# A 32-wide triangular inverse by five products that carry N X instead of eight, with the key gates' scaling on GpSimd

**Profiler page.** One profiled execution on the slowest core, in us unless ns is written; L12 is line 12 of the kernel. 1 busy time (PEld: TensorE's weight loads), 2 busy tenths in 40 slices (PEclk: granted clock), 3 DMA queues, 4 the chain that ended last, 5 costly groups with the idle time before them and its releaser, 6 DMA issues. The chain is left out here.

```text
span 803.8 us, 21681 instructions; the slowest of 8 cores (787.5 to 803.8 us)
## 1 busy us (share of the span) xinstructions
PE 741.5 (92%) x9512; PEld 599.4 (75%) x9512; DVE 389.4 (48%) x644; ACT 283.4 (35%) x604; POOL 100.2 (12%) x167
## 2 busy tenths in 40 slices
PE   3699999999996799999999999997999999989996
PEld 2567687777885689999999899886544467679842
DVE  3666323766014447887888768611370033423231
ACT  5533111223002345666666654422323144500101
POOL 1000244223204110111011101000204000000000
PEclk9679999999997578999999979955799999999999
DMA  8970311000214400000000300001489260029550
GB/s 253 331 215 1 118 35 53 27 27 27 72 60 129 160 2 3 3 5 4 4 4 4 135 2 4 4 2 60 174 233 341 88 278 2 0 71 337 201 204 26
DMA packets 16865, 74.37 MB, mean 93 GB/s; under 512 B 1890, under 2 KB 2274, under 8 KB 14468
## 3 DMA queue, kind: packets, MB, share of 16 engines
q1 hardware_dynamic: 16436, 71.51, 26.4%
q10 hardware_dynamic: 336, 1.47, 0.5%
HBM read 70.98 MB, written 2.00 MB: 91 GB/s over the span
## 5 line engine op out<-in xcount | busy, mean ns | idle before, releaser
L295 PE MATMUL front_banks<-h_hi,in_hi 128*128 128x512 f32 (+1 forms) x288 | 74.5, 367 | 1.9 <-ACT h_hi L555 1.2
L295 PE MATMUL front_banks<-h_hi,in_lo 128*128 128x512 f32 (+1 forms) x288 | 72.7, 361 | 0.0
L295 PE MATMUL front_banks<-h_lo,in_hi 128*128 128x512 f32 (+1 forms) x288 | 71.1, 359 | 0.0
L295 PEld LDWEIGHTS front_banks<-h_hi,in_hi 128*128 128x128 f32 x288 | 48.7, 191 | 13.5 <-ACT h_hi L555 3.3
L295 PEld LDWEIGHTS front_banks<-h_hi,in_lo 128*128 128x128 f32 x288 | 48.5, 191 | 8.7
L295 PEld LDWEIGHTS front_banks<-h_lo,in_hi 128*128 128x128 f32 x288 | 47.7, 188 | 8.8 <-issue 0.6
L450 DVE COPY rk<-front_banks 128x1280 f32<-128x1280 f32 x10 | 14.9, 1492 | 74.9 <-PE front_banks L295 74.9
L501 POOL TENSOR_TENSOR in_lo<-in_raw,in_hi 128x1024 fp32r<-128x1024 f32 x10 | 23.9, 2389 | 167.0 <-ACT in_hi L544 167.0
L1982 PE MATMUL gb_ps<-h_own,rk 128*128 128x128 f32 (+1 forms) x352 | 39.7, 275 | 1.1 <-PEq L2144 1.1
L1982 PEld LDWEIGHTS gb_ps<-h_own,rk 128*128 128x128 f32 x352 | 39.5, 191 | 1.4 <-issue 1.4
L972 ACT ACTIVATE th<-aside_ps,half_bias 128x128 f32<-128x128 f32 x104 | 29.7, 374 | 30.4 <-PE aside_ps L747 29.4
(11 more groups left out here) (305 smaller groups left out, 1507.1 us busy)
## 6 DMA issues: line engine op xcount, KB each, us to landing
rk<-w_in_dram SPq DMA_DIRECT2D x22, 512.0 KB, 6.3
in_raw<-w_in_dram SPq DMA_DIRECT2D x14, 512.0 KB, 4.1
rk<-w_merge_dram SPq DMA_DIRECT2D x3, 2048.0 KB, 10.0
gate_raw<-w_merge_dram SPq DMA_DIRECT2D x3, 2048.0 KB, 10.7
br_w<-w_merge_dram SPq DMA_DIRECT2D x6, 1024.0 KB, 14.2
x_in<-x_dram SPq DMA_DIRECT2D x10, 512.0 KB, 11.1
kk<-wm_dram SPq DMA_DIRECT2D x4, 1024.0 KB, 13.1
po_w<-w_out_dram SPq DMA_DIRECT2D x1, 4096.0 KB, 13.9
```

The lines of the kernel that those rows point to most:

```text
L295: last = nc.tensor.matmul(in_ps[unit_of(j) % 2][:, a:e], w[:, j % 2, k * P:(k + 1) * P], h[:, k, a:e], start=start, stop=stop)
```

**Starting point.**

| what | value |
|---|---|
| time, median of 3 runs | 804.45 us (803.1 to 889.68) |
| the profiled execution, slowest core (core 0) | 803.8 us |
| spans of the 8 cores in it | 787.5 to 803.8 us |
| PE busy over the span | 741.5 us, 92% |
| DVE, ACT, POOL busy | 389.4 (48%), 283.4 (35%), 100.2 (12%) us |
| recurrence: first `wda`, last `solve` product | 249.2 us, 553.1 us |
| mean granted TensorE clock, core 0 | 0.917 |

**Task.**

```python
def step(S, inp):            # per head, 64 x 64 state, forward and backward over 1024 + 256 tokens
    r_t, w_t, k_t, v_t, kk_t, a_t = inp
    s_kk = einsum('bhvk,bhk->bhv', S, kk_t)
    S = S * w_t - s_kk[..., None] * (kk_t * a_t) + v_t[..., None] * k_t
    y = einsum('bhvk,bhk->bhv', S, r_t) if emit else None
    return S, y
# a = sigmoid(a0 + ad @ a_up);  k_t = k * (1 + (a - 1) * k_a);  w = exp(-exp(...))
```

**Patch.** The product of each level now yields N X itself. `carry[0]` starts as N (GpSimd folds the two 32-column halves of `near` into it); at each level VectorE turns the last product, spreads the part that belongs to the level into `joint[j]`, and one set of 16 products of `joint[j]` with `carry[j]` follows. Five sets replace eight; the last takes X, kept by a mask in `carry[4]`. The four `pairs` copies are gone. ScalarE copies four results per step as before. The multiply of the key gates by the inverse decay (`gains`) goes from VectorE to GpSimd; the keys are written once to `bk` by one multiply of 128 partitions instead of two of 64, and the removals are copied by GpSimd (`again`) to the third slot. Masks are stored once and broadcast in the read. `seen` is cleared by GpSimd. The four engines' order lists are written anew.

```diff
-    K, B, K_AGAIN = range(3)
+    B, K, B_AGAIN = range(3)
+    SPREAD_BEFORE = {0: (3, 0), 4: (0, 2), 1: (4, 0), 2: (1, 1), 3: (2, 1)}
+    level_ps = [low_ps[:], low_ps[:], low_ps[:], high_ps[:, 0], high_ps[:, 0]]
...
-        def joints(self, s, bank, x, done):
+        def carried(self, s, j):
+
+            pe = self.eng
+            wait(pe, f"joint{j}", s + 1)
+            wait(pe, f"carry{j}", s + 1)
+            if j == 0:
+                wait(pe, "carry3", s)
+            if j == 3:
+                wait(pe, "full", s)
...
             for p, c in both:
                 i = c * PAIRS + p
                 for e in range(2):
                     rows = rows_of(e)
-                    last = nc.tensor.matmul(bank[rows, i, :], near[s % 3][e][rows, c, p, :], x[rows, i, :], start=True, stop=True)
-            last.then_inc(S[done], 1)
...
+                    last = nc.tensor.matmul(level_ps[j][rows, i, :], joint[j][rows, i, :], carry[j][rows, i, :], start=True, stop=True)
+            last.then_inc(S[f"carried_mm{j}"], 1)
...
+        def carry(self, s, j):
             act = self.eng
...
+            wait(act, f"turned{j}", s + 1)
+            wait(act, f"carried_mm{j}", s)
+            nc.scalar.activation(carry[j][:], level_ps[j - 1], ACT.Copy).then_inc(S[f"carry{j}"], 1)
...
         def added(self, s):
             dve = self.eng
             wait(dve, "scaled_gains", s + 1)
             wait(dve, "tok_mm", s - 1)
-            for e, slot in enumerate((K_AGAIN, K)):
-                rows = rows_of(e)
-                last = nc.vector.tensor_tensor(bk[s % 2][rows, :, :, slot, :], chunks(seg(rk, slice(T_K, T_K + PAIRS), s))[rows],
-                                               chunks(g_e[:])[rows], ALU.mult)
-            last.then_inc(S["added"], 1)
+            nc.vector.tensor_tensor(bk[s % 2][:, :, :, K, :], chunks(seg(rk, slice(T_K, T_K + PAIRS), s)), chunks(g_e[:]),
+                                    ALU.mult).then_inc(S["added"], 1)
...
+        def joint(self, s, j):
+
             dve = self.eng
...
+            if j:
+                wait(dve, f"carried_mm{j - 1}", s + 1)
+            else:
+                wait(dve, "carry0", s + 1)
+            earlier, by = SPREAD_BEFORE[j]
+            wait(dve, f"joint{earlier}", min(s + by, STEPS))
+            nc.vector.transpose(flat(turned[:]), flat(level_ps[j - 1] if j else carry[0][:])).then_inc(S[f"turned{j}"], 1)
+            wait(dve, f"turned{j}", s + 1)
+            wait(dve, f"carried_mm{j}", s)
+            nc.vector.copy_predicated(joint[j][:].rearrange("p i (b t) -> p i b t", b=2),
+                                      on_groups(keep.m_level[j]).rearrange("p i (b t) -> p i b t", b=2),
+                                      turned[:, :, None, :].broadcast_to([P, GROUPS, 2, HALF])).then_inc(S[f"joint{j}"], 1)
+
+        def kept(self, s):
+
             dve = self.eng
...
+            wait(dve, "carried_mm3", s + 1)
+            wait(dve, "carried_mm4", s)
+            nc.vector.copy_predicated(carry[4][:], on_groups(keep.m_kept), high_ps[:, 0]).then_inc(S["carry4"], 1)
...
+        def gains(self, s):
+            pool = self.eng
+            wait(pool, "key_gates", s + 1)
+            wait(pool, "falls", s + 1)
+            nc.gpsimd.tensor_tensor(g_e[:], g_e[:], inv[:], ALU.mult).then_inc(S["scaled_gains"], 1)
...
+        def again(self, s):
+
+            pool = self.eng
+            wait(pool, "removed", s + 1)
+            wait(pool, "tok_mm", s - 1)
+            nc.gpsimd.tensor_copy(bk[s % 2][:, :, :, B_AGAIN, :], bk[s % 2][:, :, :, B, :]).then_inc(S["again"], 1)
+
+        def fold(self, s):
+
+            pool = self.eng
...
+            for e in range(2):
+                rows = rows_of(e)
+                wait(pool, f"near{e}", s + 1)
+                part = near[s % 3][e][rows].rearrange("p c u t -> p (c u) t")
+                self.link(nc.gpsimd.tensor_tensor(carry[0][rows], part[:, :, 0:HALF], part[:, :, HALF:CHUNK], ALU.add))
+            pool.sem_inc(S["carry0"], 1)
```

More of the change, by code:

```diff
@@ L116, in spread @@
             rows = slice(at, at + n)
-            self.link(self.nc.gpsimd.tensor_copy(dst[rows], self.work[rows, None, rows].broadcast_to([n, GROUPS, n])))
+            self.link(self.nc.gpsimd.tensor_copy(dst[rows], self.work[rows, rows]))
     def near(self):
@@ L138, in level, with kept @@
         self.spread(self.keep.m_level[j], CHUNK)
-    def pairs(self):
+    def kept(self):
         keep, work, link = self.keep, self.work, self.link
-        cut_pairs = work[:].rearrange("p (n two) -> p n two", two=2)
+        half = HALF // 2
+        blocks = work[:].rearrange("p (n h) -> p n h", h=half)
         link(self.nc.gpsimd.memset(work[:], 1.0))
[L144 to L147, removed]
+        self.cut(work[:], -1, [[1, P]], -1)
+        self.cut(blocks, 0, [[-half, P // half], [0, half]], 1)
+        self.cut(blocks, half - 1, [[half, P // half], [0, half]], -1)
+        self.spread(keep.m_kept, HALF)
         link(self.nc.gpsimd.memset(keep.left[:], 0.0))
@@ L342, in norms @@
                         pe.wait_ge(kk_root, n - 1)
-                    nc.tensor.matmul(side_ps[:, n % 2, 0:e - a], keep.head_ones[:, 0, :], sq[:, a:e], start=True, stop=True).then_inc(kk_mm, 1)
+                    nc.tensor.matmul(side_ps[:, n % 2, 0:e - a], keep.head_ones[:], sq[:, a:e], start=True, stop=True).then_inc(kk_mm, 1)
             pe.wait_ge(id_done, 1)
@@ L521, in _ @@
                     masks.near()
-                if 5 <= j <= 8:
-                    masks.level(j - 4)
+                if 5 <= j <= 9:
+                    masks.level(j - 5)
                 if j == 9:
-                    masks.pairs()
+                    masks.kept()
                 if j == 10:
@@ L648, in recurrence @@
     part = lambda name: sb(name, [P, GROUPS, HALF])
[L649 to L652, removed]
+    joint, carry = [sb(f"joint{j}", [P, GROUPS, CHUNK]) for j in LEVELS], [part(f"carry{j}") for j in LEVELS]
+    turned, high_inverse, high_turned = map(part, ("turned", "high_inverse", "high_turned"))
     corner, edge = part("corner"), [part(f"edge{b}") for b in range(2)]
@@ L1182, in pairs @@
             dve = self.eng
-            wait(dve, "near0", s + 1)
-            wait(dve, "near1", s + 1)
-            wait(dve, "low_y1_mm", s)
-            for g in range(4):
-                here = near[s % 3][g // 2][quarter(g), :, :, g % 2 * HALF:(g % 2 + 1) * HALF]
-                last = nc.vector.copy_predicated(pairs[quarter(g)], keep.m_level[0][quarter(g)], here.rearrange("p c u t -> p (c u) t"))
-            last.then_inc(S["pairs"], 1)
-        def spread(self, j, src):
-            return nc.vector.copy_predicated(joint[j][:].rearrange("p i (b t) -> p i b t", b=2),
-                                             keep.m_level[j][:].rearrange("p i (b t) -> p i b t", b=2),
-                                             src[:, :, None, :].broadcast_to([P, GROUPS, 2, HALF]))
@@ L1198, in low_x0, with turned @@
+        def kept(self, s):
             dve = self.eng
[L1199 to L1203 removed]
+            wait(dve, "carried_mm3", s + 1)
+            wait(dve, "carried_mm4", s)
+            nc.vector.copy_predicated(carry[4][:], on_groups(keep.m_kept), high_ps[:, 0]).then_inc(S["carry4"], 1)
+        def turned(self, s):
             dve = self.eng
[L1205 to L1207 removed]
@@ L1304, in totals, with clear @@
             nc.gpsimd.tensor_copy(total[s % 4][:], grown[s % 2][:, :, CHUNK:CHUNK + 1]).then_inc(S["totals"], 1)
+        def again(self, s):
[5 more added lines that the diff above has]
+            pool = self.eng
+            wait(pool, "carried_mm0", s)
+            wait(pool, "totals", s)
+            wait(pool, "back", sum(reverse for _, reverse in STREAMS[:s + 1]))
+            wait(pool, "key_gates", min(s + 2, STEPS))
+            for e in range(2):
[4 more added lines that the diff above has]
+            pool.sem_inc(S["carry0"], 1)
+        def clear(self):
+            pool = self.eng
+            wait(pool, "side_mm", len(SIDE))
+            nc.gpsimd.memset(seen_all[:], 0.0).then_inc(S["seen_clear"], 1)
         def backward(self, s):
@@ L1332, in _ @@
             t = Tensor(pe)
-            for v in range(-5, STEPS):
-                if emits(v + 2) and on(v + 2):
-                    t.seen(v + 2)
+            for v in range(-4, STEPS + 1):
+                if on(v):
+                    t.carried(v, 4)
+                if on(v - 1):
+                    t.from_state(v - 1, 1)
+                if v == -1:
+                    t.side(8)
+                if on(v + 2):
+                    t.scores(v + 2)
+                if on(v - 1):
+                    t.solve(v - 1, 1)
+                if on(v + 1):
+                    t.carried(v + 1, 1)
+                if v == -2:
+                    t.side(4)
+                if on(v):
+                    t.corner(v)
+                if on(v - 1):
+                    t.ends(v - 1, 1)
+                if on(v + 2):
```

(200 more changed lines are left out.)

236 lines of the change are left out of this document (33 added, 203 removed).

**Predicted.** TensorE was taken to bound the recurrence at 18.2 us a step; three sets fewer leave 15.35 us, 37 us over 13 steps, about 30 after 7 off for gaps and ends, hence 774 us, range 760 to 796.

**Effect.** Faster: a run takes 6.6% less time than it did.

The kernel after takes 753.83 us in the median of 5 runs, the kernel before 804.45 us. The ratio leaves out the runs in which the cores of one half of the chip ran at a lower clock; it is 0.9339 with a 95% interval of 0.9259 to 0.942, or 53 us of 804.45. The forecast was 774 us, within 760 to 796, so the kernel is faster than the range allowed.

The account below looks back on a forecast made before the run.

Parts of the forecast that it names:

- TensorE set the pace of the recurrence: Middle of the recurrence: TensorE busy 50.00 of 50 us at full clock, VectorE 40, ScalarE 33; a step takes 18.2 us.
- 37 us less a fifth, 30: Recurrence: three sets removed free 37 us over 13 steps; a fifth off for TensorE's gaps, about 30 us.
- 0.95 us of a step: Each recurrence step: removing one set frees 0.95 us of its 1.1, since neighbouring sets overlap; three free 2.85 us.
- The first and last steps, where chains of waits count, give back less.: Ends of the recurrence: less saving than in the middle; no separate size, included in about 37 - 7 = 30 us.
- the sum: Whole recurrence: 37 us from the sets, less 7, gives about 30 us.
- The gaps that VectorE leaves lower the granted clock in the middle too.: Middle of the recurrence, strongest counter-case: over 20 us a step; six such steps of 13 give about 810 us.
- 13.1 us of work, 85% of the new step: VectorE per recurrence step: from 14.6 us, loses copies, gains and a key multiply, adds about 1.6 us; 13.1 left.
- 15.35 us a step with a fifth of the saving taken off: Recurrence step: 18.2 us less 2.85 leaves 15.35; a fifth of the saving is lost to TensorE gaps.
- 0.7 us of VectorE per step: Recurrence step: VectorE loses the gains multiply, 0.7 us, which GpSimd takes within an estimated 3.5 us a step.

**Why the prediction was right about the sets and too small in its sum.**

What was right: that TensorE set the pace of the recurrence (13 steps of about 18 us), that leaving out three of the eight sets of 16 products is the main cause of the gain, and about what a set is worth in a step. This is the main cause of the measured outcome: with three of the five sets issued twice in the new kernel, nothing else changed, it took 0.9779 of the time of the kernel before instead of 0.9339. The sets alone are worth 0.044, 35 us of 804.45 (33 us by the recurrence alone), of a gain of 53 us. The forecast had them at 37 us less a fifth, 30. A set was forecast at 0.95 us of a step; with eight and with five sets in the new order the first seven steps took 18.4 and 15.9 us on the mean, so it is 0.84 us, and 0.93 in the steps where TensorE had no gap (18.4 to 15.6).

What failed, step by step:

- "The first and last steps, where chains of waits count, give back less." This is the step that failed, and with it the sum, which had no term for the new order. From the first `wda` (the recurrence's first instruction on ScalarE) to the first finished inverse the kernel after was 17.8 us shorter on the slowest core (some 12 us by the medians of the cores), and the last five steps were 20.7 us shorter, more than the seven in the middle (15.5 us). The sets account for part of this only. With eight sets in the new order the recurrence was 18 us shorter than before, by medians of the cores: the start 7.5 us, the last five steps 10.8 and the end behind them 2.3 us shorter, the seven steps in the middle 2.1 us longer. The three sets then gave 4.2 us at the start, 17.5 in the middle and 10.3 in the last five steps: for the sets by themselves the last steps did give back somewhat less, 2.1 us each for 2.5.
- The start has one cause that an experiment shows. The new order spreads eleven products whose weights arrive by DMA. With them bunched in the first three steps as before, the new kernel was about 10 us slower (0.9479 against 0.9339 and 0.9363), TensorE waited 7.8 us for these weights instead of 3.8, and start-to-first-inverse was 58.8 us instead of 50.3.
- "The gaps that VectorE leaves lower the granted clock in the middle too." The forecast took the clock for a risk of the new kernel; it was a cost of the old one. The kernel before spent 46 to 87 us of the recurrence at the lower of TensorE's two levels (0.5, 1.2 GHz), depending on the core, the kernel after 7 to 24 us; from 300 to 400 us it kept full clock with VectorE 90 to 93% busy. This goes with the new order and the work moved along with it, not with the number of sets: with eight sets in the new order the median core had 18 us of low clock, with the three sets all but left out in the old one 74. On core 0 before, TensorE stood still for 1.0 us ahead of a `corner` product of the last step but one, because the transposed inverse wasn't there, and 1.4 us after this hole the clock fell and stayed low for 51 us, past the end of the recurrence; its last two steps took 39.7 us, those of the new kernel 25.1. All eight cores had this hole and lost their clock behind it, for 10 to 51 us. A hole of 1.5 us put at that place in the new kernel brought the low clock back on all eight cores and cost 5.6 to 6.9 us, its own length included. The new kernel's own holes in its last two steps, of up to 0.5 us, did not. How much of the old kernel's end is due to its hole of 1.0 us was not measured by itself. The Trainium skill, TensorE: Matmul & The Clock Gate, section "What's actually happening", says that the throttled state is the default and activity lifts it. The traces agree as to the fall, which came behind a hole here; they do not as to the lift, as half clock went on from 520.6 to 571.8 us on core 0 of the kernel before although TensorE was busy for 19.33 of the 20 us from 520 us on.
- The gain is not additive, which the sum took for granted. With 14 of the 16 products of three sets left out in the old order, where the waits are laid for eight, the middle steps fell from 18.0 to 16.3 us, but the start took 62 to 70 us, much of it at half clock, and the kernel gained only 0.011 (9 us; 16 us by the recurrence alone). The rest of the change (the order, and the work moved between engines), with eight sets, gained 0.022 (18 us). Together they gained 0.066.
- That VectorE would have 13.1 us of work, 85% of the new step, was too low. It is busy 45.13 and 46.69 of 50 us, 90 and 93%. From the fifth step on it holds TensorE up: two copies of the state (`begin`) join, TensorE waits 0.5 us for them in each step and is busy 15.79 of 16.3 us. In the steps before, of 15.1 and 15.6 us, TensorE is busy without a gap, so what made 15.1 into 15.6 stays open. Part of VectorE's time is what GpSimd does meanwhile: the two copies took 0.41 and 0.45 us before and 0.86 and 1.47 us now; two multiplies of 128x512 (into `th` and `ar`) took 0.65 and 0.66 us before and 0.86 us on the mean from 300 to 400 us now, but 0.68 and 0.69 us in steps where nothing of GpSimd's fell beside them, and up to 1.75 us beside its multiply. The forecast of 15.35 us a step with a fifth of the saving taken off, 15.9 us, agrees with the measured mean of the first seven steps, 15.9 us; there is some luck in this, since the set was sized 0.1 us too high and the gaps of TensorE are 0.5 us in three steps of seven and none in the others.
- Moving the multiply of the key gates by the inverse decay to GpSimd was taken for 0.7 us of VectorE per step. With it back on VectorE the steps were 15.8 and 16.1 us instead of 15.6 and 16.3: nothing in sum, as in the steps with the two copies what it saves (0.69 us) is lost in the slowed copy (1.47 instead of 0.83 us). The Trainium skill, GPSIMD Engine Reference, section "Key points", says that GpSimd shares its SBUF interfaces with VectorE and that instructions of VectorE with two SBUF inputs contend; these durations agree. The kernel with it on VectorE was yet 0.017 to 0.02 slower, 14 to 16 us; on five of its eight cores the clock fell at 455 to 459 us, and these took 252 to 259 us for the recurrence, the others 244 to 252 like the kernel after. That is 7 us between the slowest cores, and the rest of the 14 to 16 is not accounted for. That a hole of 0.74 us brought the low clock is argued, not shown: all eight cores had it.

Left open: how the 18 us that are not the sets' divide by cause. By place, 7.5 us are the start's, where the side products alone are worth about 9 to 11 in the kernel after, and 10.8 the last five steps', 8.9 of them the last two, which take 29.8 us with eight sets in the new order and 35 to 40 before. That the clock is most of these 8.9 us is argued from the added hole.

**What to carry to other kernels.**

Where an engine is full and its work is cut, the cut shows in full only if the order of work is laid anew for it: here five sets for eight gained 9 us in the old order (16 in the recurrence alone) and 35 us in the new. Look for short holes on TensorE at the ends of a pipelined loop, not only for its busy share: a hole of 1.5 us cost 4 to 5 us more through the clock. Before an elementwise multiply goes to GpSimd, look at what VectorE runs at that moment; the gain can be handed back there.

**What the runs showed of the hardware.**

- A single hole of 1.0 us near the end of the recurrence before, and one of 1.5 us put there in the new kernel, was followed within 4 us of its beginning by half clock on all eight cores, for 10 to 51 us before and 10 to 14 us in the experiment. On core 0 of the kernel before, TensorE was busy 19.33 of 20 us in this state.
- No length of hole parts the cases. In the last 20 us of the recurrence after, with holes of 0.26 to 0.88 us and TensorE busy 14.06 of 20 us, core 7 stayed at full clock until 501.8 us, behind a hole of 1.70 us; but on cores 0, 1 and 6 the clock fell ahead of that hole. In the new kernel with three sets issued twice, a hole of 0.72 us was followed by half clock on core 7, one of 1.69 us on core 1 was not. A hole of 0.74 us, the same on all eight cores of the kernel with the multiply on VectorE, was followed by half clock on five.
- VectorE's predicated copy of 128x256 fp32 took 0.41 or 0.45 us with GpSimd idle, 0.83 to 0.86 us beside GpSimd's adds of two tensors and 1.47 us beside its multiply of two 128x512 fp32 tensors; that multiply itself took 1.38 us on the mean. VectorE's own multiplies of 128x512 took 0.69 us alone and 1.75 us beside it. All through GpSimd's operations with one tensor or none they took no longer, once on each of the eight cores: 0.69 to 0.71 us beside a multiply by scalars, 0.68 us beside a fill.
- The same kernel differs by 10 us and more from chip to chip, in stages with the same instructions: everything behind the recurrence took 242.0 to 248.9 us on the cores of one chip, 10 to 23 us of it at half clock, and 248.7 to 262.9 us on another, 48 to 106 us of it at half clock. The recurrence took the same on both, 249.7 and 249.6 us by the medians of the cores.
